# Scaling of the S5 blocks on VectorE, and a new order of ScalarE's and TensorE's work around the first drive

### What is the reference?

```python
h = x
for i in range(2):
    u = rmsnorm(h, mix_norm_w[i])
    h = h + (ssd_mixer(u, ...) if i == 0 else s5_mixer(u, ...))
    h = h + conv_ffn(rmsnorm(h, ffn_norm_w[i]), ...)
    h = h + (p[i] @ ple_w_proj[i]) * sigmoid(rmsnorm(h, ple_norm_w[i]) @ ple_w_gate[i])
return rmsnorm(h, final_norm_w)

def s5_mixer(u, ...):          # two directions d, complex states of 64 groups
    drive = q * (u_group @ b)             # q from the decay lambda_d
    state = associative_scan(lambda_d, drive)
    y = sum over d of Re(c_d @ state) + d_skip * u
    g = gelu(y)
    h = g @ w_glu + b_glu
    return h[..., :1024] * sigmoid(h[..., 1024:])
```

### Which lines change?

VectorE scales all blocks: 0 before the correction of the diagonal, 1 and 2 after the first two GLU remainders, and block b + 3 after the states of block b. On ScalarE the evictions of block 1's transposed table come in halves around the GLU roundings and the kernel eviction, and the last two tiles of u (6 and 7) are written after them and saved later still. The last PLE step rounds and splits no GLU unit. On TensorE the second half of block 1's transposes stands behind `drive(0)`. The fetch `slot_ahead(0, 0)` is issued ahead of the last two sines of the FFN of layer 0, not after them and the next rounding.

```diff
 # GpSimd
             pool.memset(mrow1[:, :, NCH:NCH + 1], 0.0).then_inc(s5_zero, 1)
-            for b in range(1, NB):
-                pool.wait_ge(ul_in[b % 4], 16 * (b // 4) + 16)
-                pool.wait_ge(u_scaled, b)
-                pool.tensor_tensor(lifted(b), lifted(b), rstd5[:, 1, :].unsqueeze(1).to_broadcast([P, GB, NCH]), ALU.mult
-                                   ).then_inc(u_scaled, 1)
 # ScalarE, S5 mixer
                     act.activation(rstd5[:, 0, :], rstd5[:, 0, :], ACT.Sqrt).then_inc(std_done, 1)
+                    v_out(1, 0, 2)
+                    hi_to(U["glu"])
+                    decay_row(0)
+                    hi_to(U["glu"] + 1)
+                    kernel_out(1)
+                    v_out(1, 2, 4)
+                    bq_mask(2)
                     for m in (6, 7):
                         u_out(m)
+                    decay_row(1)
+                    v_out(2)
+                    for m in (6, 7):
                         u_save(m)
-                    v_out(1)
-                    kernel_out(1)
-                    decay_row(0)
-                    hi_to(U["glu"] + 1)
-                    decay_row(1)
-                    bq_mask(2)
-                    v_out(2)
 # ScalarE, FFN and PLE
                                 u_hi(r, m, UH[layer])
+                            if (layer, i) == (0, 3):
+                                act.wait_ge(unit_done, U[("ple", 0)])
+                                slot_ahead(0, 0)
                             if layer == 0:
                                 sines(2 * i)
                                 sines(2 * i + 1)
                 u = U[("ple", layer)]
                 hi_to(u + 2)
-                if layer == 0:
-                    act.wait_ge(unit_done, u)
-                    slot_ahead(0, 0)
                 std(r)
                 for i in range(4):
-                    hi_to(u + GATE[i] + 3)
+                    hi_to(u + (GATE[i] + 3 if layer == 1 or i < 3 else PROJ[3]))
 # VectorE, S5 mixer
-                    dve.wait_ge(ul_in[0], 16)
-                    dve.tensor_tensor(u_first[:], u_first[:], rstd5[:, 1, :].unsqueeze(1).to_broadcast([P, GB, NCH]),
-                                      ALU.mult).then_inc(u_scaled, 1)
+                    def scale_lifted(b):
+                        dve.wait_ge(ul_in[b % 4], 16 * (b // 4) + 16)
+                        dve.tensor_tensor(lifted(b), lifted(b), rstd5[:, 1, :].unsqueeze(1).to_broadcast([P, GB, NCH]),
+                                          ALU.mult).then_inc(u_scaled, 1)
+                    scale_lifted(0)
...
                     lo_to(U["glu"] + 1)
+                    scale_lifted(1)
+                    scale_lifted(2)
                     for b in range(NB):
                         drives(b)
                         states(b)
+                        if b + 3 < NB:
+                            scale_lifted(b + 3)
 # VectorE, PLE
-                    lo_to(u + GATE[i] + 3)
+                    lo_to(u + (GATE[i] + 3 if layer == 1 or i < 3 else PROJ[3]))
 # TensorE, S5 mixer
                     kernels(1)
-                    v_transposes(1)
+                    v_transposes(1, 0, 2)
                     keep_clock(8, bank(0)[:, 0:P])
                     drive(0)
+                    v_transposes(1, 2, 4)
```

### What did one profiled run look like?

How to read it: one execution, slowest core, us unless ns; L and a number is a source line. 1 busy time by engine, 2 the same in 40 slices (tenths; PEclk the granted TensorE clock), 3 DMA queues, 4 the chain that set the end, 5 groups by cost and what they waited for, 6 DMA issues and landing times.

```text
span 1574.6 us, 20540 instructions
## 1 busy us (share of the span) xinstructions
PE 1511.6 (96%) x7507; PEld 1232.1 (78%) x7507; DVE 1164.1 (74%) x1366; ACT 738.7 (47%) x1121; POOL 211.3 (13%) x228
## 2 busy tenths in 40 slices
PE   7998999999989999999999889999999999999998
PEld 5866777677678788888877778898888888888887
DVE  6787688668777999978998959965676766743354
ACT  4663545444645455234456453233365555532244
POOL 0345011020114800000022120000100000000001
PEclk9999999999999999999999999799999999999999
DMA  4613225144216334543445688823233333323232
GB/s 123 202 58 119 67 88 166 40 148 134 67 60 128 103 124 137 193 152 120 138 149 194 241 274 265 249 71 108 94 94 93 94 99 100 107 91 98 86 93 88
DMA packets 192235, 199.03 MB, mean 126 GB/s; under 512 B 47886, under 2 KB 178526, under 8 KB 188062
## 3 DMA queue, kind: packets, MB, share of 16 engines
q1 hardware_dynamic: 182782, 186.47, 37.7%
q10 hardware_dynamic: 9376, 11.54, 2.3%
HBM read 169.47 MB, written 28.51 MB: 126 GB/s over the span
## 4 chain that ended last, share of the span: by engine, by line
PE 73%; DVE 15%; issue 4%; ACT 3%; DMA 3%; SPq 0%; POOL 0%; ACTq 0%; DVEq 0%; POOLq 0%
PE ring L2204 22%; PE ring L2205 21%; PE ring L2214 21%; DVE rb L1969 2%; DVE w_lo L1550 1%; DVE cc L1676 1%; PE pe_s L2497 1%; DMA w_raw<-in_ssd_w_out 1%; PE ring L2477 1%; DVE cc L2075 1%; DMA w_raw<-in_ple_w_gate 1%; ACT w_hi L1058 1%; DVE zs L1861 1%; PE ring L2355 1%; DVE ytmp L1852 1%
## 5 line engine op out<-in xcount | busy, mean ns | idle before, releaser
L2204 PE MATMUL ring<-uh,w_hi 128*128 128x512 f32 (+1 forms) x1160 | 460.4, 397 | 16.0 <-ACT w_hi L1058 9.4
L2205 PE MATMUL ring<-ul,w_hi 128*128 128x512 f32 (+1 forms) x1160 | 454.8, 392 | 0.0
L1058 ACT ACTIVATE w_hi<-w_raw 128x1024 fp32r<-128x1024 f32 (+1 forms) x233 | 239.5, 1028 | 430.0 <-PE ring L2205 331.8
L1550 DVE TENSOR_TENSOR w_lo<-w_raw,w_hi 128x1024 fp32r<-128x1024 f32 (+1 forms) x233 | 280.1, 1203 | 170.6 <-PE ring L2214 124.3
L2214 PE MATMUL ring<-uh,w_lo 128*128 128x512 f32 (+1 forms) x1160 | 286.8, 389 | 1.2 <-DVE w_lo L1550 1.2
L2204 PEld LDWEIGHTS ring<-uh,w_hi 128*128 128x128 f32 (+1 forms) x1160 | 219.5, 189 | 70.3 <-issue 14.0
L2205 PEld LDWEIGHTS ring<-ul,w_hi 128*128 128x128 f32 (+1 forms) x1160 | 219.4, 189 | 47.3 <-issue 1.7
L2214 PEld LDWEIGHTS ring<-uh,w_lo 128*128 128x128 f32 (+1 forms) x1160 | 217.1, 187 | 47.5 <-DVE w_lo L1550 1.9
L2204 PE MATMUL ring<-gh,w_hi 128*128 128x512 f32 x480 | 187.4, 390 | 4.2 <-ACT w_hi L1058 3.0
L2205 PE MATMUL ring<-gl,w_hi 128*128 128x512 f32 x480 | 186.8, 389 | 0.0
L2075 DVE SCALAR_TENSOR_TENSOR cc<-cin,par,cc 128x512 f32<-128x512 f32 x176 | 132.0, 812 | 1.0 <-ACT cc L1454 1.0
(11 more groups left out here) (363 smaller groups left out, 2017.5 us busy)
## 6 DMA issues: line engine op xcount, KB each, us to landing
w_raw<-in_ffn_w_up SPq DMA_DIRECT2D x88, 512.0 KB, 3.5
w_raw<-in_ffn_w_down SPq DMA_DIRECT2D x40, 512.0 KB, 3.4
w_raw<-in_ssd_w_in SPq DMA_DIRECT2D x32, 512.0 KB, 4.2
s_tables<-tab SPq DMA_DIRECT2D x16, 1024.0 KB, 5.0
slot<-s_tables SPq DMA_DIRECT2D x12, 1024.0 KB, 7.0
fwd<-log_decays SPq DMA_DIRECT2D x16, 512.0 KB, 5.5
w_raw<-in_ssd_w_out SPq DMA_DIRECT2D x16, 512.0 KB, 3.5
w_raw<-in_ple_w_gate SPq DMA_DIRECT2D x16, 512.0 KB, 3.5
```

What stands on the lines that cost most here:

```text
L1058: act.activation(w_hi[u % 2][:, 0:n], w_raw[:, u % 2, 0:n], ACT.Copy).then_inc(hi_done, 1)
L1550: dve.tensor_tensor(w_lo[u % 2][:, 0:n], w_raw[:, u % 2, 0:n], w_hi[u % 2][:, 0:n].bitcast(F32), ALU.subtract).then_inc(lo_done, 1)
L2204: pe.matmul(o, wh[:, k, c], rh[:, k0 + k, :], start=first and k == 0, stop=False)
L2205: mm_ = pe.matmul(o, wh[:, k, c], rl[:, k0 + k, :], start=False, stop=False)
```

### How long did it take before?

| | before |
|---|---|
| median of 3 runs | 1574.48 us |
| the profiled execution's own time | 1576.35 us |
| its span | 1574.6 us |
| busy: PE, DVE, ACT, POOL | 96%, 74%, 47%, 13% |
| mean granted TensorE clock | 0.985 |
| chain that ended last: PE, DVE, ACT, DMA | 73%, 15%, 3%, 3% |
| w_hi L1058 (`hi`), w_lo L1550 (`lo`), mean of one | 1028 ns, 1203 ns |

### What happened to the run time?

Run time went down by 0.57%.

| | before | after |
|---|---|---|
| median, first comparison | 1575.20 us (20 runs, 1567.28 to 1583.15) | 1564.53 us (20 runs, 1560.36 to 1575.40) |
| ratio, 95% interval | | 0.9943 [0.9924, 0.9962] |
| median, second comparison | 1574.41 us (24 runs) | 1567.19 us (7 runs) |
| ratio, 95% interval | | 0.9955 [0.9932, 0.9978] |
| the profiled execution's own time, its span | 1576.35 us, 1574.6 us | 1575.33 us, 1573.5 us |

The ratio of 0.9943 is 9.0 us of 1575.2; the medians lie 10.7 us apart, the means 8.8. Executions of one kernel differ by up to 16 us before and 15 after, and the profiled execution of the changed kernel is among its longest; its span alone would tell of 1 us. So the two traces are read by distances between events, not by their spans, and a second trace of the changed kernel (own time 1565.53 us) stands beside the first.

What follows compares the result with a forecast made beforehand. TensorE's products were taken to set the pace outside the stretch from the first per-layer embedding to the S5 mixer, where VectorE has hardly a gap in five blocks. 2.5 + 3.2 + 1.3 = 7.0 us, 1574.5 to 1567.5, range 1562 to 1573.

Steps and rivals of the forecast that it cites:

- The first drive: Start of the S5 blocks: with half the transposes and two u tiles behind the drive, VectorE starts 3.2 us earlier.
- GpSimd's scaling: First five S5 blocks: five scans each lose 0.92 us, five scalings of 0.65 join VectorE's loop; net gain 1.3 us.
- The slot fetch: First layer's per-layer embedding: fetch issued about 3 us sooner, so the late gate weights come earlier; gain 2.5 us.
- No new wait: S5 blocks: blocks of u have landed 4 to 6 us before VectorE would want them, so no new wait.
- GLU rounding worth nothing: Last sigmoids: no longer held up by GLU rounding, but this gives nothing, as TensorE's own queue runs until then.
- The clock as the way to the other side: S5 blocks: TensorE's clock falls in another block too, costing about 10 us, time 1577.5; chance of slower 0.06.

Runs made afterwards that it cites:

- second comparison: The changed kernel run again with no edit, against the kernel before: median 1567.19 us, ratio 0.9955 [0.9932, 0.9978].

### Why was the prediction right, and where it was not?

It forecast 7.0 us less, 1567.5 us, and 9.0 us were measured (1564.53 us, ratio 0.9943 [0.9924, 0.9962]). The main cause that the time bears out is that VectorE, which paces the S5 blocks, begins the first of them 4.0 us sooner, as TensorE and ScalarE now do the work that its drive doesn't need after that drive: this order alone, put into the kernel before, gave 2.5 us (0.3 to 4.9), and taken alone out of the changed kernel it cost 5.5 (2.2 to 8.6). VectorE also needs 0.5 us less for each of the first five blocks, and the gate of the per-layer embedding comes 2.6 us sooner, but neither of these parts showed in the time when it was taken away alone, so some half of the gain is seen only as distances in traces. That the three forecast terms add up near the measured time is therefore in part luck. Point by point:

- **The first drive, forecast 3.2 us.** The path was right: TensorE was held 2.77 us by a transpose eviction behind two casts of u on ScalarE, and with that half moved behind the drive VectorE is the last to be ready. From the first scaling to the first rotation both traces of the kernel before show 9.77 and 9.75 us, both of the changed one 5.79 and 5.78: 4.0 us. The term was too small because the way to the drive was counted too long: from the square root of the norm to the end of the second rounding the sum had 4.5 us and the trace has 4.0 (0.5 of it a wait; the two evictions, two roundings and the decay row overlap at their ends and took 3.5), and the remainder and two scalings took 2.4 us, not 2.6. With only the old order put back into the changed kernel this distance was 11.4 us, 1.6 of it because matmuls ran at half clock, and 5.5 us (2.2 to 8.6) of the time were lost again, 2.3 and 3.3 at equal granted clock (5 and 3 executions): of the three parts the only one that the time shows by itself.
- **GpSimd's scaling, forecast 1.3 us.** Mechanism right, size of the distance too small: first to sixth rotation is 67.30 and 67.55 us before, 65.00 and 64.62 after, 2.6 us. A scaling on VectorE was counted with 0.65 us; it adds 0.39, since from the start of the last operation of a block to the next rotation, which depends on it, 0.81 us pass without a scaling between them and 1.20 with one. With GpSimd scaling again, and the rest of the change kept, the same stretch took 66.52 us, and a rotation of 1.22 us beside a scaling took 2.33. The time of that kernel was only 0.3 us above (-2.8 to +3.1), and at equal granted clock 1.3 us below (6 executions against 8), so the time does not show that this term is paid.
- **The slot fetch, forecast 2.5 us.** The stretch from the last FFN update to the first gate eviction is 2.6 us shorter: 21.9 on average in the four traces with the early fetch, 24.5 in the four with the late one. So the size of the distance was right, though the fetch moved by 6.1 us and not by the 3 forecast. But with the fetch alone put back the time did not return (-0.5 us, -2.8 to +1.5), which leaves out the 2.5 us: this term is not paid by itself. The sum of the three distances, 4.0 + 2.6 + 2.6 = 9.2 us, is near the 9.0 measured, but it leaves out the stretch behind them, from the sixth rotation to the GLU, which moved by +2.9 us in one trace of the changed kernel and by -4.2 in the other.
- **"No new wait".** This step failed. The prediction had the blocks of u land early and so no new wait. They came in time but for one 0.30 us late; what it did not look at was the rows of the Toeplitz tables, which TensorE needs for the products within a chunk and which come from DRAM. TensorE waits for them in neither trace of the kernel before, and in all six traces of kernels with all or part of the change, 1.2 to 5.5 us. In the first trace of the changed kernel one such wait is 3.3 us, TensorE then runs the next products at half speed (granted clock 0.50), and from the sixth rotation to the GLU it takes 66.95 us against 64.21 before; in the second trace the waits are 1.2 us and the stretch 59.90. Part of it is that TensorE itself comes sooner: before, it began these products of the sixth block 79.5 us behind the first rotation, after outputs of 6.28 us and a drive of 7.03, mostly at half clock; in the first trace of the changed kernel it was ready after 75.9 us and the rows came at 79.2. From TensorE's timeline of that first trace:

```profile
1007.35 3.74 PE L2484 MATMUL ring<-ul,slot 128*128 128x64 f32 x32
1014.38 3.67 PE L2494 MATMUL pe_s<-ul,tz 128*128 128x64 f32 x16 [3.30 <-DMA tz<-s_k]
1017.85 1.91 PE L2440 MATMUL pe_e<-eye,slot 128*128 128x128 f32 x8
...
1029.28 1.95 PE L2494 MATMUL pe_s<-ul,tz 128*128 128x64 f32 x16
```

  The within-chunk products took 3.67 us after the wait and 1.95 in the next block. The wait may be why the order put alone into the kernel before, with its 4.0 us at the first drive, brought only 2.5 us (0.3 to 4.9): its trace has 3.6 us of the wait, but it is of the longest of 12 executions, and their mean granted clock was 0.001 lower, some 1 us. That was argued from the trace; no run took the wait away.
- **GLU rounding worth nothing.** Fits the traces: from the first gate eviction to the first scaling it is 50.4 and 50.3 us before, 50.5 and 49.5 after, while traces of one kernel differ by 1 us; no run isolated it, as it went with the order in both runs that moved that.
- **The clock as the way to the other side.** The prediction's rival was that the clock falls in another block too. At least one execution took it: in the first trace of the changed kernel the within-chunk products ran at half clock in the fourth and in the sixth block, and this execution took 1575.33 us. The median time did not go that way, and the clock is not the main cause of the gain either: at a granted clock of 0.990 to 0.9925 the kernels are 7.9 us apart, at 0.985 to 0.9875 5.4 us. On the one chip that ran both with the clock known, its means differ by 0.0006, some 0.6 to 0.9 us. How much the clock adds beyond that, up to 3 us by the means over all chips, is open.

### What carries over to other kernels?

Between engines that meet by semaphores, look for work ahead of the first instruction of a long in-order chain that the chain doesn't need: moving it behind started the chain 4.0 us sooner here, and the time shows 2.5 to 5.5 us of it. A GpSimd operation beside a VectorE-paced loop can be paid on VectorE anyway, 0.9 to 1.1 us for each scaling here, while VectorE took it over for 0.39; that this shortens the kernel too was not shown. A shorter distance in a trace is not yet a shorter kernel: the early fetch gave 2.6 us of the one and, taken away alone, nothing of the other. And when a chain gets faster, check every transfer that feeds it, not only those that the change touches; and where single runs differ by more than the effect, compare means at equal clock, and use distances between events to see where the time went.

### What did the runs show of the hardware that was not expected?

- **The clock sets the scatter.** Executions of the same kernel on the same chip ran from 1568.22 to 1585.35 us with the mean granted clock from 0.995 to 0.983. TensorE changes in stretches between 2.4 and 1.2 GHz (granted clock 1.00 and 0.50), and the same 32 output matmuls took 6.28 or 3.52 us. The Trainium skill, TensorE: Matmul & The Clock Gate, section "Part 1: The HAM clock gate (the "warmup" mystery)", describes a clock that is halved while TensorE has little to do; the traces agree in this: the 3.50 us at half clock in the old order followed a wait of 2.77 us. But the kernel before waited as long there and its same matmuls took 1.95 us, so the wait alone doesn't decide it.
- **The DMA engines became fuller.** In the 53 us from the first rotation they were busy 0.83 and 0.80 of the time in the two traces before, at 254 and 250 GB/s; in the two of the changed kernel it is 0.87 and 0.96, at 260 and 292 GB/s, with the same bytes moved in all.
